# A decoder layer on eight cores: two inputs moved whole at the start, and two broadcast constants brought as one row and spread by TensorE

**Profile.** The page is one execution under the profiler, slowest core; times in us unless marked ns, Lnnn a source line. Parts: engine busy times, 40 slices in busy tenths (PEclk is TensorE's granted clock), DMA queues, the critical chain, the costliest instruction groups (busy, mean ns, idle before and its releaser), DMA issues.

```text
span 822.0 us, 10883 instructions; the slowest of 8 cores (816.0 to 822.0 us)
## 1 busy us (share of the span) xinstructions
PE 778.4 (95%) x4333; PEld 535.2 (65%) x4333; DVE 591.7 (72%) x682; ACT 434.5 (53%) x527; POOL 156.5 (19%) x127
## 2 busy tenths in 40 slices
PE   7999999999979999999998999999999999999885
PEld 7998989999845698565554555555555554555443
DVE  3466689894523245999886878888778787787796
ACT  2333122202312122888885677677666666666785
POOL 2156467681135300000110111101000000000000
PEclk9999999999999999999999999999999999999998
DMA  8999987889998999999999999999999999999991
GB/s 249 330 328 327 306 255 248 259 245 317 301 335 262 302 334 336 325 337 339 329 339 318 344 343 345 331 336 348 343 335 332 338 344 336 330 342 341 338 346 42
DMA packets 41526, 257.68 MB, mean 313 GB/s; under 512 B 5006, under 2 KB 5134, under 8 KB 15234
## 3 DMA queue, kind: packets, MB, share of 16 engines
q1 hardware_dynamic: 31638, 222.34, 80.9%
q0 software_dynamic: 9472, 33.99, 13.0%
q10 hardware_dynamic: 366, 0.66, 0.3%
HBM read 255.90 MB, written 1.07 MB: 313 GB/s over the span
## 4 chain that ended last, share of the span: by engine, by line
DMA 41%; PE 27%; DVE 14%; ACT 4%; issue 3%; POOL 2%; DVEq 0%; ACTq 0%; POOLq 0%
DMA weight_slot<-wide 20%; DMA weight_slot_keys<-wide 16%; PE acc L1088 14%; PE acc L809 7%; DVE w_lo L1814 4%; PE acc L885 4%; DVE s_raw L1626 3%; DMA page<-cache_v,rows 3%; DVE w_lo_more L1814 2%; DVE page L1624 2%; DMA page<-cache_k,rows 2%; ACT w_hi L1306 2%; PE ps_on L906 2%; POOL page L728 1%; DVE w_lo L1549 1%
## 5 line engine op out<-in xcount | busy, mean ns | idle before, releaser
L1814 DVE TENSOR_TENSOR w_lo<-weight_slot,w_hi 128x1024 fp32r<-128x1024 f32 x94 | 112.5, 1221 | 32.5 <-ACT w_hi L1306 31.7
L1306 ACT ACTIVATE w_hi<-weight_slot 128x1024 fp32r<-128x1024 f32 x94 | 97.5, 1057 | 54.4 <-DMA weight_slot<-wide 50.0
L1088 PE MATMUL acc<-w_hi,in_hi 128*65 128x512 f32 x288 | 115.3, 400 | 8.6 <-DVE w_lo L1814 7.9
L1088 PE MATMUL acc<-w_hi,in_lo 128*65 128x512 f32 x288 | 113.7, 395 | 0.0
L1088 PE MATMUL acc<-w_lo,in_hi 128*65 128x512 f32 x288 | 113.1, 393 | 0.0
L1088 PE MATMUL acc<-w_hi,hid_hi 128*65 128x512 f32 x192 | 78.9, 411 | 6.6 <-DVE w_lo L1814 6.2
L1088 PE MATMUL acc<-w_hi,hid_lo 128*65 128x512 f32 x192 | 75.6, 394 | 0.0
L1088 PE MATMUL acc<-w_lo,hid_hi 128*65 128x512 f32 x192 | 75.5, 393 | 0.0
L772 POOL TENSOR_TENSOR relu_sq<-relu 65x512 f32<-65x512 f32 x16 | 22.2, 1390 | 268.3 <-ACT relu L1393 268.3
L809 PE MATMUL acc<-x_chunk,weight_slot 128*128 128x129 f32 x544 | 64.8, 279 | 6.9 <-DMA weight_slot<-w_in 5.9
L809 PEld LDWEIGHTS acc<-x_chunk,weight_slot 128*128 128x128 f32 x544 | 63.1, 194 | 8.6 <-DVE x_chunk L1466 4.4
(11 more groups left out here) (294 smaller groups left out, 1583.8 us busy)
## 6 DMA issues: line engine op xcount, KB each, us to landing
weight_slot<-wide SPq DMA_DIRECT2D x63, 1024.0 KB, 18.0
weight_slot_pages<-wide SPq DMA_DIRECT2D x30, 1024.0 KB, 17.4
weight_slot<-w_in SPq DMA_DIRECT2D x27, 1024.0 KB, 10.7
weight_slot_dead<-wide SPq DMA_DIRECT2D x22, 1024.0 KB, 18.0
weight_slot_sums<-wide SPq DMA_DIRECT2D x22, 1024.0 KB, 17.7
weight_slot_keys<-wide SPq DMA_DIRECT2D x21, 1024.0 KB, 18.0
weight_slot_mix<-w_in SPq DMA_DIRECT2D x7, 1024.0 KB, 10.9
x_rest<-x_rest SPq DMA_DIRECT2D x4, 770.0 KB, 12.7
```

The costliest lines, as they stand in the source:

```text
L1088: ins = pe.matmul(acc[0:TO, bank, :], x[:, t, :], w[:, k * BANK:(k + 1) * BANK], start=(m == FIRST_PIECE[e] and k == 0 and ins is None), s ...
L1306: act.activation(wide_hi(m), slot[slot_of(s)][:, at:at + PIECE], ACT.Copy).then_inc(whi_done, 1)
L1814: dve.tensor_tensor(wide_lo(m), slot[slot_of(s)][:, at:at + PIECE], wide_hi(m).bitcast(F32), ALU.subtract).then_inc(wlo_done, 1)
```

**Old kernel.**

- median of 3 runs: 847.69 us (831.91 to 853.45)
- the profiled execution's own time: 823.81 us
- its span, slowest core (cores 816.0 to 822.0): 822.0 us
- busy: PE / DVE / ACT / POOL: 95% / 72% / 53% / 19%
- chain that ended last: DMA 41%, PE 27%, DVE 14%, ACT 4%, issue 3%
- moved by DMA: 257.68 MB, mean 313 GB/s
- `g_final` by its DMA, 65 partitions: 520.0 KB, issued at 418.2 us
- `b_row` by its DMA, 128 partitions of 8 x 64 floats: 256 KB, issued at 205.9 us, landed after 12.3 us

**Computes.**

```python
z = rmsnorm(h, g_mix) @ w_in                       # q | k | v | u | v_g, 1024 columns each
o = rmsnorm(attend(q, k, v, lam), g_sub) * (1 - lam_init)   # two softmax maps, 8 heads
gv = rmsnorm(gelu(z_g), g_v)
mixed = einsum('gts,bnsgc->bntgc', tril(w_s), gv) + b_s     # the gate's bias b_s
sg = gelu(z_u) * mixed
h = h + concatenate([o, sg]) @ w_out
h = h + square(relu(rmsnorm(h, g_ffn) @ w_up)) @ w_down     # hidden width 8192
h = h + (p_i @ w_ple_proj) * sigmoid(rmsnorm(h, g_ple) @ w_ple_gate)
y = rmsnorm(h, g_final)                                     # the final factors g_final
```

**Modification.**

`x_chunk` and slab 0 are each moved by one DMA in place of two, `x_chunk` first and the norms' factors (`gains`) behind it; ScalarE and TensorE wait for the whole of each. `b_row` is loaded as one row of 2 KB into partition 0. TensorE multiplies it by a row of ones into `ps_o` at `ft == 3`, and ScalarE copies it out at `ft == 5`. `g_final` is loaded as one row of 8 KB, spread by four matmuls into the four `proj` banks ahead of the wide piece `FIRST_PIECE[14]`, and copied out by ScalarE in four copies, every second piece from the sixth behind it.

```diff
+G_SPREAD_AT = OUTS + 10
@@ SyncE
+            sp.dma_start(x_chunk[:, :, :], t_in["x_chunk"]).then_inc(chunk_in, 16)
             sp.dma_start(gains[:, :], t_in["gains"]).then_inc(gains_in, 16)
-            sp.dma_start(x_chunk[:, half(0), :], t_in["x_chunk"][:, half(0), :]).then_inc(chunk_in[0], 16)
-            sp.dma_start(slot[0][:, 0:HALF_K * P], slab_source(0)[:, 0:HALF_K * P]).then_inc(first_half_in, 16)
-            sp.dma_start(x_chunk[:, half(1), :], t_in["x_chunk"][:, half(1), :]).then_inc(chunk_in[1], 16)
-            sp.dma_start(slot[0][:, HALF_K * P:], slab_source(0)[:, HALF_K * P:]).then_inc(slab_in[0], 16)
-            for s in range(1, K0):
+            for s in range(K0):
                 slab(s)
...
-                    sp.dma_start(g_final[:, :], t_in["g_final"].to_broadcast([TO, D])).then_inc(g_final_in, 16)
+                    sp.dma_start(g_final[0:1, :], t_in["g_final"]).then_inc(g_final_in, 16)
@@ GpSimd
-            pool.wait_ge(chunk_in[1], 16)
+            pool.wait_ge(chunk_in, 16)
@@ TensorE
                 if s == Q0:
                     pe.wait_ge(chunk_scaled, 1)
-                    pe.wait_ge(first_half_in, 16)
-                    w = slot[0][:, :].rearrange("p (k n) -> p k n", n=P)
-                else:
-                    w = take_slab(s)
+                w = take_slab(s)
                 for k in range(KT):
                     if s == Q0 and k == HALF_K:
                         pe.wait_ge(chunk_scaled, 2)
-                        take_slab(s)
...
+                if ft == 3:
+                    pe.wait_ge(gate_const_in, 16 * GATE_CONSTS)
+                    pe.wait_ge(max_ready, 1)
+                    pe.matmul(ps_o, ones[0:1, :], b_row[0:1, :, :].rearrange("p g n -> p (g n)"),
+                              start=True, stop=True).then_inc(b_spread, 1)
...
-                            pe.wait_ge(seq_done, 1)
+                            pe.wait_ge(g_final_ready, OUTS)
...
+            def spread_g_final():
+                pe.wait_ge(g_final_in, 16)
+                pe.wait_ge(res_ready, OUTS)
+                pe.wait_ge(seq_done, 1)
+                pe.wait_ge(b_row_ready, 1)
+                for j in range(OUTS):
+                    pe.matmul(proj[j][0:TO, :], ones[0:1, 0:TO], g_final[0:1, j * BANK:(j + 1) * BANK],
+                              start=True, stop=True).then_inc(g_spread, 1)
             for m in range(PIECES):
+                if m == FIRST_PIECE[G_SPREAD_AT]:
+                    spread_g_final()
                 wide_piece(m)
@@ ScalarE
+            act.wait_ge(chunk_in, 16)
             for i in range(2):
-                act.wait_ge(chunk_in[i], 16)
                 act.activation(chunk_sq[:, half(i), :], x_chunk[:, half(i), :], ACT.Square).then_inc(chunk_squared, 1)
...
-                    act.dma_start(b_row[:, :, :], t_in["b_own"].to_broadcast([P, G, OWN])
+                    act.dma_start(b_row[0:1, :, :], t_in["b_own"]
...
+                if ft == 5:
+                    act.wait_ge(b_spread, 1)
+                    act.activation(b_row[:, :, :].rearrange("p g n -> p (g n)"), ps_o, ACT.Copy
+                                   ).then_inc(b_row_ready, 1)
...
+            def g_final_out(j):
+                act.wait_ge(g_spread, j + 1)
+                act.activation(g_final[:, j * BANK:(j + 1) * BANK], proj[j][0:TO, :], ACT.Copy
+                               ).then_inc(g_final_ready, 1)
             for m in range(PIECES + LAG):
...
+                if 0 <= m - FIRST_PIECE[G_SPREAD_AT] - 6 < 2 * OUTS and m % 2 == 0:
+                    g_final_out((m - FIRST_PIECE[G_SPREAD_AT] - 6) // 2)
@@ VectorE
             dve.wait_ge(mixed, 1)
+            dve.wait_ge(b_row_ready, 1)
...
-                    dve.wait_ge(g_final_in, 16)
+                    dve.wait_ge(g_final_ready, OUTS)
```

More of the change, by code:

```diff
@@ L484, in build_layer @@
         group_done = sem("group_done")
-        chunk_in = [sem(f"chunk_in{s}") for s in range(2)]
+        chunk_in = sem("chunk_in")
         lam_in = sem("lam_in")
-        first_half_in, gains_in, const_in = sem("first_half_in"), sem("gains_in"), sem("const_in")
+        gains_in, const_in = sem("gains_in"), sem("const_in")
         gate_const_in = sem("gate_const_in")
@@ L523, in build_layer @@
         ws_ready, mixed = sem("ws_ready"), sem("mixed")
+        b_spread, b_row_ready = sem("b_spread"), sem("b_row_ready")
+        g_spread, g_final_ready = sem("g_spread"), sem("g_final_ready")
         gate_part, u_gelu, gate_ready = sem("gate_part"), sem("u_gelu"), sem("gate_ready")
```

**Estimate beforehand.** The wide stage, 500 of 822 us, was taken as bound by the weight stream. Terms 1.6 + 0.4 + 0.5 - 1.0 - 0.5 gave 1.0 us gained, up to 3; likeliest time 846 us, range 830 to 853.

**Outcome.** Change in run time: -0.41%.

The changed kernel took 0.9959 of the time of the one before, with a 95% interval of 0.9947 to 0.9971: faster by 0.41%, or about 3.4 us (2.4 to 4.4) on a kernel of 822 to 831 us. The medians of all nine executions each are 828.32 us after and 846.45 us before. The views after the change are of core 4 (span 817.2 us, clock 0.988), beside core 5 of before; cores 6 and 7 of that execution had clocks of 0.952 and 0.951 and are not used.

A forecast was written before the change was run, and what follows sets the result against it.

The forecast's parts named there:

- the final factors' load: Wide stage: final factors shrink from 520 KB to 8 KB, 0.53 MB at 338 GB/s, about 1.6 us gained.
- TensorE's four spreads: Wide stage: final factors' spreads add about 4 us on TensorE, 0.5 us counted as loss, the rest slack against the weights.
- The bias: Between 200 and 300 us: 0.26 MB fewer, 0.4 us counted as gain; its spread on TensorE's path costs about 1 us.
- The start: Kernel start: whole transfers let TensorE begin near 12.5 us and run through; unit 0 ends 0 to 1 us earlier, 0.5 counted.
- The strongest way to slower: Spreads block TensorE before the pieces, or whole inputs delay the first slabs' release: 851 us; slower by over 2%, chance 0.04.

The follow-up runs named there:

- run 87: Not a run label: core 4 of the kernel before had run 87 matmul records in 20 us, against 94 after the change.

**Why the prediction was right in direction and short in size.**

The prediction was a gain of 1.0 us, up to 3 if the stream took all, a time of 846 us and a 90% chance of staying within 2%. The change gave 0.9959 (0.9947 to 0.9971), 3.4 us. On the 847.69 us of before this is 844.2 us, inside the range of 830 to 853. The range was as wide as the scatter of the executions and so tests little: the plain median of the nine executions after, 828.32 us, lies just under it. Its own sum, 847.69 less 1.0, gives 846.7 us and not 846. The direction and the place of the main gain were right, and the size was a third of what came.

**The main cause of the gain is the final factors' load, taken off a saturated weight stream.** With this load and its spreads changed alone the kernel took 0.9973 of the time (0.9959 to 0.9988), 2.2 us of the 3.4; the mean of the single cores fell by 1.3 us, with a standard error of 0.5. The stream was full before and after (DMA share 1.00 from 400 to 500 us, 338 and 336 GB/s), as the prediction said.

**The load was priced by its bytes alone, and that was the term that was too small.** The forecast took 0.53 MB at 338 GB/s, 1.6 us, and less 0.5 us for TensorE that made 1.1 us, where the part alone measured 2.2 us. Such a load costs more than its bytes in this stream, as more of them show. Twelve more loads of the same size, eight slabs apart, should have cost 18.9 us by their bytes. As broadcasts of the one row they cost 39.8 us in a single execution, 31 us in the mean of the cores. With 65 different rows they cost 32 us on the slowest core (ratio 1.0391, 1.0364 to 1.0417), 2.7 us a load, and 2.2 us a load in the mean of the cores. The stream's rate from 500 to 700 us was 323 and 334 GB/s on that core, against 340 and 338 on core 5 of the kernel before. It was no cheaper with 64 rows (1.0436) or with 128 rows (1.0397), so neither the repeated row nor the number of partitions or of DMA engines is the reason. With 128 rows a stream slower by 3 to 4% while the loads went on, and their bytes, make up 30 of the 33 us. Why a load of another kind slows the stream beside its bytes stays open. That the single load of this kernel cost as much as each of the twelve is inferred; the interval of the part alone, 1.0 to 3.4 us, also holds the forecast's 1.1 us.

The Trainium skill, "DMA: Bandwidth & Descriptors", section "Why a DMA increments its semaphore by 16 and not by 1", says that a transfer is shared out to the largest number of engines, at most 16, that divides its outermost size, which is 13 for 65 rows. The trace agrees: each load of 65 rows has 13 small packets and each of 64 rows has 16, though the time did not follow.

**TensorE's four spreads were nearly free, as forecast, and the reason is the slabs under way.** They took 3.6 us and halved the pace of the pieces for a while (31 matmul records in 10 us, 8 of them the spreads', against 43 to 44), with the DMA share at 0.99, and TensorE then ran 94 records in 20 us, where it had run 87. The slack is finite. With the spreads made five times over the kernel went from 0.9959 to 1.0241: the DMA began to run dry about 15 us after the spreads' start, moved 0 GB/s from 510 to 520 us, and 23 us of streaming were lost. This was more than the time of the added spreads at the usual pace, 14.4 us, since the granted clock fell to 0.50 under them and all twenty took 31 us in place of 18. The 0.5 us counted for the four spreads can't be told from zero.

**The bias brought no gain, and the forecast gave it none.** The prediction had 0.4 us gained and 1.0 us lost, a loss of 0.6. With the bias alone changed the kernel took 823.69 and 827.2 us against 822.9, and the mean of the cores rose by 0.9 us with a standard error of 0.8. The price of its spread was read from matmuls at the full clock, two records of 592 ns; on five of eight cores the clock was lower there and the records took over 1 us each.

**The start did not work as said.** The prediction let TensorE begin near 12.5 us on whole inputs, run through and end the first unit of 32 matmuls up to 1 us earlier, which frees the first slab's buffer. With the start changed alone TensorE began at 11.8 us (mean of eight cores, 9.9 before) and ran through, but the buffer was free at 18.0 us, and at 17.7 us before. The step that failed is the pace of that unit. The later units take 3.7 us for 32 matmuls, and this one took 6.2 us. It did not wait for data: TensorE was busy throughout, but the granted clock was 0.50 on all eight cores from 12 to 14 us, after TensorE had been idle for 4 to 6 us. In the kernel before it was 0.50 there too on five of the eight, but part of the unit was done by then. On core 4 after the whole change it started 11 matmuls in 2 us at 0.50 and 20 at 1.00. The forecast had the start's clock before it (a mean of 0.94 over 30 us) and put it at nothing. The last projection unit began at 214.9 us in both. The start alone measured 821.6 us against 822.9, 1.3 us less, and 0.9 us less in the mean of the cores with a standard error of 0.7, which is not told from zero. The parts add up to 2.2 + 1.3 - 0.9 = 2.6 us, where 3.4 (2.4 to 4.4) were measured; of the three only the first is resolved.

**The strongest way to slower, TensorE's work in front of the pieces, is real but needs more of it.** It was put at 851 us, for 4 us on TensorE and 2 at the start. Four spreads were absorbed, twenty were not: they made the kernel 2.41% slower (1.0241) than before the change.

**What to carry to other kernels.**

In a stage where the DMA share is 1.00, count a constant's load with its bytes at the stream's own rate as the least it costs, and measure by repeating it: here a load of 0.53 MB was worth 1.6 us by bytes, 2.2 us (1.0 to 3.4) when taken off, and 2.7 us by twelve more of them. Replacing a broadcast by one row and a spread on TensorE pays there as long as the spread is shorter than the slabs already under way, here about 15 us. Where the stream is not full and TensorE is nearly the limit, as under the bias (DMA share 0.94, TensorE busy 95 us in 100), the same trade showed no gain. Read the price of TensorE's work with the granted clock of the place where it will stand: the same record took 587 ns at 1.00 and 1056 ns at 0.50.

**What the runs showed of the hardware.**

- TensorE lost its clock while its records left no gap. During the repeated spreads, matmuls with one row of 128, PE was busy 10.00 us in 10 and the granted clock was 0.50; just before, in the pieces, it was 1.00. With the four spreads of the final factors alone it was 0.70 to 0.92 in the lowest window of 10 us on seven of eight cores, where the kernel before had 1.00 on all eight from 480 to 510 us. A lower clock also came without spreads: 0.83 from 440 to 450 us on core 5 of before, with TensorE busy 6.68 of 10 us. The Trainium skill, "TensorE: Matmul & The Clock Gate", Part 1, names 1.2 and 2.4 GHz as the two levels. The records fit them: 1056 ns a record at 0.50 and 587 ns at 1.00, with starts 0.85 and 0.43 us apart.
- After an idle stretch of 4 to 6 us at the start TensorE worked at a granted clock of 0.50 on all eight cores from 12 to 14 us, with the start changed, and its first 32 matmuls took 6.2 us in place of 3.7.
- The added loads slowed neighbouring cores unequally. With 65 rows the spans of cores 0 to 3 were 835.5, 851.2, 853.1 and 837.6 us, where before cores 0 to 3 had 816.0 to 819.8 us. The slowest core sets the metric, so it rose by more than the mean. With 128 rows the eight spans lay closer together, from 843.1 to 851.7 us. The Trainium skill, "HBM Reference", section "Specifications (TRN2)", says that two cores share one memory's bandwidth; no run here had one of them idle.
